# A transposed x, its stick-breaking keys first, and the first four low parts on VectorE

## The chip, the cores and the metric

One Trainium2 chip, 8 NeuronCores, one program on all of them with no exchange between cores. The time is the device time of the slowest core, in microseconds, as the median of several runs. The profile is one execution, read on its slowest core (core 2).

## What is computed

One layer of a hybrid decoder, all in 32-bit floats, with SEQ 512, D 1024, 4 heads of 128 and 256 memory tokens:

```python
h = RMSNorm(x);  kv = RMSNorm(mem) @ w_mem_kv
gdn q|k|v, z, a, b, sb q|k|v, mem q, gates = h @ w_in
A: gated DeltaNet: short causal conv + SiLU on q, k, v; L2-normed q, k; per-head decay;
   chunks of 64 with a triangular solve; state recurrence; gated per-head RMSNorm
B: stick-breaking attention, QK-norm        C: softmax cross-attention into mem, QK-norm
x += (sum_i sigmoid(gate_i) * (branch_i @ W_br_i)) @ W_o
x += relu(RMSNorm(x) @ W_up)^2 @ W_down
```

Each core owns 64 query tokens. It computes keys and values for the whole (zero-padded) context ahead of them, and everything else for its own rows only.

## The kernel before

**Pieces and stages.** `Plan` lists the dense work as stages, each cut into pieces. Context stages (`memk`, `memv`, `ab`, `gdnk`, `gdnv`, `sbk`, `sbv`) multiply weights with all tokens; they take their weights in halves of 1024 columns (512 KB). `high_part` (ScalarE, L969) rounds a half to `w_hi` in fp32r, `low_part` (GpSimd, L551) subtracts to `w_lo`; three halves are in flight (`SPLIT = 3`), the parts of half n+2 are made where half n opens. Each product is three matmuls (L568 to L570): high x high, high x low, low x high. A half of `gdnk`, `gdnv`, `sbk` or `sbv` is 4 pieces, 24 matmuls of 512 columns; one of `memk` or `memv` is 2 pieces, 12 matmuls; every 512-wide stage has 4 halves, `ab` one. Own stages (`gdnq`, `q`, `gate_*`, `z`, `br_*`, `wo`, `up*`, `down*`) multiply the own 64 rows (L643; `gdnq` L615) straight from 1 MB units. `weave` puts own pieces ahead of the halves of some context stages.

**Weights.** SP issues all transfers in one order. Units go to a ring of 3 slots, and once `sbv` is done also to `late_ring` and later to `mixers`. A load waits for the low part or piece that frees its slot, and what is behind it in the queue waits too.

**Order.** `make_timeline` writes one list of steps; every engine walks it and does its share. Before the steps of the recurrence it is written out; then `FILLED` says how many entries of `FILLER` stand ahead of each step of the recurrence.

**Opening.** Six tiles of 128 tokens (2 of mem, 4 of x) arrive with tokens on partitions. Per tile `norm_T`: 8 transposes on TensorE (L670), the gain times PSUM on VectorE (L1279), the high part on ScalarE (L1033), the low part on VectorE (L1288) or GpSimd (L561). `norm_squares` (ScalarE, L1027) sums squares, `norm` (VectorE) makes the root by 12 small steps (`rsqrt`, L1185 to L1191). The factors of x are applied late: `norm_rows` spreads them over a row by one product with ones (L678), ScalarE copies (L1036), VectorE scales `h_own` (L1303) and each evacuation of `gdnk` and `gdnv` (L1202). The order is `memk`, `memv`, `ab`, `gdnk`, `gdnv` (with `q` and two of four `gate_mem` pieces woven in), `gdnq`.

**The middle.** `conv_taps` (VectorE, L1327, three per head and part), `decay_logits` (L1308 to L1317, with functions of ScalarE in the middle of it), `silu` (L1058, L1338), `k_squares` (ScalarE, L1070), `k_sums` (32 one-column matmuls, L703), `k_norms`, `q_scale` (L1373), `q_T` (L1094), `memk_norms` (L1293, L1298) and `memk_T` (L650, L1040).

**Recurrence.** `gdn_gram` and `gdn_beta` per tile of 128 tokens (L797 to L805, L1426 to L1442), then `solve_rows` (L824), `solve` (VectorE, 30 steps, L1466), `inv_T` 0 (L650, waits for L1481), and so on. Fillers before: 16 `sbk` and 16 `sbv` pieces, then `z`, `sbk_sums` (L725), `sbk_norms` (L1380) and the rest.

## Time and profile before

| what | us |
|---|---|
| median of 3 runs | 393.58 (392.51 to 395.75) |
| the profiled execution | 395.76 |
| its span on the slowest core | 393.9 |
| spans of the 8 cores | 384.2 to 393.9 |
| mean granted TensorE clock of the cores | 0.928 to 0.981 |

The span runs from the first to the last instruction. An engine is busy while it executes; a matmul's duration overlaps with that of the next, so the step from one to the next is the cost of one. The chain of waits follows the work that ended last back through what released it.

### The profile page before, as it was taken

Reading aid. Unit: us, or ns where it says so; the run is one execution under the profiler, and the core shown is the slowest. Engines: PE = TensorE matmul, PEld = TensorE weight load, DVE = VectorE, ACT = ScalarE, POOL = GpSimd, SP = SyncE. Lnnn points to the kernel's source line nnn. Section 1 sums busy time; section 2 is a strip of 40 time slices with the busy share of each in tenths; the row PEclk is TensorE's granted clock in tenths of the full one; section 3 lists DMA queues with packets and bytes.
Section 4 is the critical chain, followed back from the end, with each engine's and each line's share of the span. In section 5 each row is a group of like instructions: output and inputs, shape, how many; then the busy total and the mean of one; then the engine's idle time right before and its main releaser. Section 6 shows DMA issues by size and latency. Waiting matters only on the chain.

```text
span 393.9 us, 4527 instructions; the slowest of 8 cores (384.2 to 393.9 us)
## 1 busy us (share of the span) xinstructions
PE 358.6 (91%) x1796; PEld 228.4 (58%) x1796; DVE 180.6 (46%) x373; ACT 110.2 (28%) x177; POOL 65.4 (17%) x33
## 2 busy tenths in 40 slices
PE   0696969999999999899999999999987899999995
PEld 0484836666666287687888777687662233333331
DVE  0678992018744929885842845543434111000100
ACT  2357752422612054352030234512111000000000
POOL 1367860422420031423000000000000000000000
PEclk9997896999997899999998999999999888888887
DMA  7992380266454383203049991831999999999951
GB/s 169 305 328 107 118 307 3 63 227 244 138 217 179 106 319 109 87 19 108 0 135 308 309 383 43 319 108 39 321 315 329 348 349 334 345 336 351 334 229 27
DMA packets 12581, 82.89 MB, mean 210 GB/s; under 512 B 1552, under 2 KB 1680, under 8 KB 3216
## 3 DMA queue, kind: packets, MB, share of 16 engines
q1 hardware_dynamic: 12560, 82.60, 61.2%
q8 instruction: 14, 0.23, 0.2%
q14 instruction: 7, 0.06, 0.1%
HBM read 82.33 MB, written 0.26 MB: 210 GB/s over the span
## 4 chain that ended last, share of the span: by engine, by line
PE 77%; DVE 11%; DMA 4%; issue 3%; ACT 3%; SPq 1%; POOL 1%; DVEq 0%; ACTq 0%
PE dense L643 26%; PE dense L568 7%; PE mixer L652 7%; PE dense L569 7%; PE dense L570 7%; PE mixer L643 4%; DMA ring<-in_stream 4%; PE dense L615 2%; PE mixer L904 2%; PE mixer L887 2%; PE mixer L824 2%; PE mixer L650 2%; DVE slab_G L1441 1%; DVE slab_G L1442 1%; PE mixer L703 1%
## 5 line engine op out<-in xcount | busy, mean ns | idle before, releaser
L551 POOL TENSOR_TENSOR w_lo<-ring,w_hi 128x1024 fp32r<-128x1024 f32 x24 | 59.0, 2461 | 111.0 <-ACT w_hi L969 111.0
L568 PE MATMUL dense<-hT,w_hi 128*128 128x512 f32 x96 | 40.4, 421 | 0.0
L569 PE MATMUL dense<-hT,w_hi 128*128 128x512 f32 x96 | 38.3, 399 | 0.0
L570 PE MATMUL dense<-hT,w_lo 128*128 128x512 f32 x96 | 38.1, 397 | 0.0
L643 PE MATMUL dense<-late_ring,slab_G 128*64 128x512 f32 x136 | 36.9, 701 | 0.0
L969 ACT ACTIVATE w_hi<-ring 128x1024 fp32r<-128x1024 f32 (+1 forms) x25 | 25.5, 1022 | 32.3 <-PE dense L570 19.8
L652 PE MATMUL mixer<-slab_G 128*128 128x128 f32 x192 | 27.6, 295 | 2.3 <-DVE slab_G L1495 2.3
L652 PEld LDWEIGHTS mixer<-slab_G 128*128 128x128 f32 x192 | 24.6, 203 | 7.2 <-issue 4.3
L643 PE MATMUL dense<-mixers,slab_G 128*64 128x512 f32 x104 | 28.1, 701 | 0.3 <-DVE slab_G L1522 0.3
L643 PEld LDWEIGHTS dense<-late_ring,slab_G 128*64 128x64 f32 x136 | 10.8, 156 | 22.8 <-issue 22.8
L568 PEld LDWEIGHTS dense<-hT,w_hi 128*128 128x128 f32 x96 | 18.6, 194 | 9.1 <-issue 5.4
L570 PEld LDWEIGHTS dense<-hT,w_lo 128*128 128x128 f32 x96 | 18.5, 192 | 4.1
L569 PEld LDWEIGHTS dense<-hT,w_hi 128*128 128x128 f32 x96 | 18.5, 193 | 4.0 <-issue 0.5
L1327 DVE SCALAR_TENSOR_TENSOR conv_kv<-mixers,small,conv_kv 128x511 f32<-128x511 f32 (+2 forms) x24 | 19.6, 838 | 0.7 <-DVE mixers L1202 0.2
L670 PE MATMUL mixer<-const,slab_G 128*128 128x128 f32 x48 | 8.2, 325 | 11.9 <-DMA slab_G<-in_mem 11.9
L643 PEld LDWEIGHTS dense<-mixers,slab_G 128*64 128x64 f32 x104 | 8.7, 157 | 17.7 <-issue 17.7
L568 PE MATMUL dense<-w_hi,memT 128*128 128x512 f32 x32 | 14.6, 455 | 4.1 <-POOL w_lo L551 3.5
L643 PE MATMUL mixer<-ring,h_own 128*64 128x512 f32 x64 | 17.2, 663 | 0.7 <-DVE small L1321 0.7
L1533 DVE COPY slab_G<-mixer 128x256 f32<-128x256 f32 x4 | 1.7, 423 | 31.5 <-PE mixer L941 31.5
L1202 DVE TENSOR_TENSOR mixers<-dense,norm_rows 128x512 f32<-128x512 f32 x8 | 5.5, 691 | 19.8 <-PE dense L570 19.8
L670 PEld LDWEIGHTS mixer<-const,slab_G 128*128 128x128 f32 x48 | 6.8, 168 | 13.2 <-issue 9.3
L643 PE MATMUL dense<-late_ring,h_own 128*64 128x512 f32 x56 | 13.7, 604 | 0.0
(265 smaller groups left out, 571.4 us busy)
## 6 DMA issues: line engine op xcount, KB each, us to landing
ring<-in_stream SPq DMA_DIRECT2D x33, 1024.0 KB, 6.5
late_ring<-in_stream SPq DMA_DIRECT2D x27, 1024.0 KB, 12.1
mixers<-in_stream SPq DMA_DIRECT2D x13, 1024.0 KB, 15.5
slab_G<-in_x SPq DMA_DIRECT2D x4, 512.0 KB, 13.6
ring<-in_stream SPq DMA_DIRECT2D x3, 512.0 KB, 6.2
slab_G<-in_mem SPq DMA_DIRECT2D x2, 512.0 KB, 8.6
const<-in_consts SPq DMA_DIRECT2D x1, 680.0 KB, 17.3
x_own<-in_x SPq DMA_DIRECT2D x2, 128.0 KB, 19.3
```

The costliest lines, as they stand in the source:

```text
L551: pool.tensor_tensor(low, raw, high.bitcast(F32), ALU.subtract).then_inc(S["low"], 1)
L568: pe.matmul(dst, lhs[0], rhs[0], start=first, stop=False)
L569: pe.matmul(dst, lhs[0], rhs[1], start=False, stop=False)
L570: return pe.matmul(dst, lhs[1], rhs[0], start=False, stop=last)
L615: ins = pe.matmul(bank[0:QIN, :], h_own[:, kt, :], unit_ap(p["units"][kt // kts], kts)[:, kt % kts, :], start=kt == 0, stop=kt == KT - 1)
L643: ins = pe.matmul(bank[half_rows(half), 0:n], a, w[:, k, half * n:(half + 1) * n], start=first, stop=last)
L650: ins = pe.transpose(dst[:, h, :], lhs[:, h, :], ident)
L652: ins = pe.matmul(dst[:, h, :], lhs[:, h, :], rhs[:, h, :], start=True, stop=True)
L670: ins = pe.transpose(pah[2 * (n % 2) + half][:, k, :], norm_source(n)[:, half, k * P:(k + 1) * P], ident)
L824: ins = pe.matmul(pa[n % 4][:, r * 256:(r + 1) * 256], spread[row // 4][:, row % 4, :], blocks, start=True, stop=True)
L969: act.activation(high, raw, ACT.Copy).then_inc(S["high"], 1)
L1327: ins = dve.scalar_tensor_tensor(out=y[:, tap:], in0=copy[:, 0:SEQ - tap], scalar=conv_c[:, CONV - 1 - tap, H + c:H + c + 1], in1=y[:, tap ...
```

## The change

x and mem also come in transposed by the host (`x_T`, `mem_T`: channels on partitions). `norm_T` is gone. `split_x` k makes the high part of channel tile k of x on ScalarE from `raw_xT` with the gain as scale, and the low part on VectorE; `split_mem` k makes both parts of mem on VectorE. `own_gains` fills `h_own`. The untransposed tiles are loaded still, for the squares. The stages now stand `sbk`, `gdnk`, `ab`, `gdnv` (with `q`), `gdnq`, `memk`; `memv`, all four `gate_mem` and `sbv` are fillers; `sbk_sums` and `sbk_norms` stand in the opening. Half 0 is computed in two parts that follow their loads. The low parts of halves 0 to 3 are on VectorE (`DVE_LOWS = 4`), from half 4 on GpSimd. The decay products go to another bank. `memT` is laid out in memory right behind the ring of weight slots instead of ahead of `conv_kv`.

```diff
+DVE_LOWS = 4
-        self.context_stage("memk", 512, MT, 0)
-        self.context_stage("memv", 512, MT, MT)
-        self.context_stage("ab", P, 1, 0)
-        self.context_stage("gdnk", 512, H, 0)
-        self.context_stage("gdnv", 512, H, 0)
-        self.own_stage("gdnq", 4, KT, 0, whole=True)
-        self.context_stage("sbk", 512, H, 0)
+        self.context_stage("sbk", 512, H, 0)
+        self.context_stage("gdnk", 512, H, 0)
+        self.context_stage("ab", P, 1, 0)
+        self.context_stage("gdnv", 512, H, 0)
+        self.own_stage("gdnq", 4, KT, 0, whole=True)
+        self.context_stage("memk", 512, MT, 0)
+        self.context_stage("memv", 512, MT, MT)
+        self.own_stage("gate_mem", 2, KT, 0)
         self.context_stage("sbv", 512, TT, 0)
...
-        self.weave(["gdnk", "gdnv", "gdnq"], ["q", "gate_mem"], 2)
+        self.weave(["gdnv", "gdnq"], ["q"], 0)
+        self.weave(["memv"], ["gate_mem"], 0)
...
-FILLER = ["sbk"] * 16 + ["sbv"] * 16 + [
-    "z", "own_gram", "sbk_sums", "z", "q_sums", "sbk_norms", "q_norms", "gate_sb", "mem_scores", "gate_sb",
+FILLER = ["gate_mem", "memv", "memv"] * 4 + ["sbv"] * 16 + [
+    "z", "own_gram", "z", "q_sums", "q_norms", "gate_sb", "mem_scores", "gate_sb",
...
-    0, 5, 1, 0, 0, 3, 2, 2, 2, 1, 3,
-    3, 0, 9, 1, 1, 1, 1, 0, 1,
-    0, 1, 2, 1, 0, 1, 3, 1, 0, 0, 0, 0,
+    0, 6, 2, 0, 0, 4, 3, 2, 2, 1, 2,
+    2, 0, 3, 1, 1, 1, 0, 0, 1,
+    0, 1, 1, 1, 0, 1, 3, 1, 0, 0, 0, 0,
...
+    for k in range(4):
+        step("split_x", k)
+    for half in range(KT // 2):
+        dense(H)
+        if half < KT // 2 - 2:
+            step("split_x", 2 * half + 4)
+            step("split_x", 2 * half + 5)
+        elif half == KT // 2 - 2:
+            step("own_gains")
+    dense(H)
+    step("norm_squares", MT, N)
+    step("sbk_sums")
+    dense(H)
     step("norm", MT, N)
...
+    dense(H)
     step("norm_rows")
...
+    step("sbk_norms")
     dense_to("gdnk")
     for j in range(H):
         step("conv_taps", j)
...
+    dense_to("ab")
+    step("norm_squares", 0, MT)
+    dense(3)
+    step("decay_logits")
+    step("norm", 0, MT)
+    for k in range(KT):
+        step("split_mem", k)
     step("silu", 0)
+    dense(5)
+    step("decay_sums")
+    step("k_squares")
     dense_to("gdnv", 2)
     step("q_scale")
-    step("k_squares")
+    step("k_sums")
     dense_to("gdnv")
+    step("k_norms")
     step("q_T")
...
     step("q_rows_T")
+    dense_to("memk")
+    step("memk_norms")
+    for m in range(MT):
+        step("memk_T", m)
...
+            sp.dma_start(small[:, 0:n_par], params).then_inc(S["params_landed"], 16)
+            load_x_T(0)
+            load_part(slice(0, HALF // 2), S["first_part_landed"])
+            load_x_T(1)
+            load_part(slice(HALF // 2, HALF), S["first_half_landed"])
+            load_x_T(2)
+            load_part(slice(HALF, UNIT), landed[0])
+            load_x_T(3)
+            load(1)
+            load_x_T(4)
+            load(2)
+            sp.dma_start(const[:, :], consts[:, :]).then_inc(S["consts_landed"], 16)
+            for n in range(MT, N_NORM, 2):
+                load_norm(n)
+            sp.wait_ge(S["low_first"], 1)
+            load(3)
+            load(4)
+            sp.dma_start(raw_memT, mem_T.rearrange("p (k m) -> p k m", m=N_MEM)).then_inc(S["mem_T_landed"], 16)
+            load_norm(0)
...
+                elif what == "split_x":
+                    k = i[0]
+                    act.wait_ge(x_T_landed[[0, 1, 2, 2, 3, 3, 4, 4][k]], 16)
+                    act.activation(hT[:, 0, k, :], raw_xT[:, k, :], ACT.Copy, scale=g1[:, k:k + 1]).then_inc(S["x_hi"], 1)
+                    if k == 0:
+                        high_part(0)
+                    elif k == 3:
+                        high_part(1)
...
+            def low_part(n):
+                h = HALVES[n]
+                dve.wait_ge(S["high"], n + 1)
+                dve.tensor_tensor(w_lo[:, n % SPLIT, :], slot_ap[slot_of[h["unit"]]][:, h["col"]:h["col"] + HALF],
+                                  w_hi[:, n % SPLIT, :].bitcast(F32), ALU.subtract).then_inc(S["low"], 1)
...
+                elif what == "split_mem":
+                    k = i[0]
+                    dve.wait_ge(S["mem_T_landed"], 16)
+                    high, gain = memT[:, 0, k, :], gm[:, k:k + 1]
+                    link(dve.tensor_scalar(high, raw_memT[:, k, :], gain, None, ALU.mult))
+                    dve.scalar_tensor_tensor(out=memT[:, 1, k, :], in0=raw_memT[:, k, :], scalar=gain, in1=high.bitcast(F32),
+                                             op0=ALU.mult, op1=ALU.subtract).then_inc(S["mem_ready"], 1)
+                elif what == "split_x":
+                    k = i[0]
+                    dve.wait_ge(S["x_hi"], k + 1)
+                    dve.scalar_tensor_tensor(out=hT[:, 1, k, :], in0=raw_xT[:, k, :], scalar=g1[:, k:k + 1],
+                                             in1=hT[:, 0, k, :].bitcast(F32), op0=ALU.mult, op1=ALU.subtract)\
+                       .then_inc(S["x_ready"], 1)
```

## Rows read from the trace of the kernel before

**Rows 1.** The page: span, busy time of each engine, and the group of low parts.

```profile
span 393.9 us, 4527 instructions; the slowest of 8 cores (384.2 to 393.9 us)
...
PE 358.6 (91%) x1796; PEld 228.4 (58%) x1796; DVE 180.6 (46%) x373; ACT 110.2 (28%) x177; POOL 65.4 (17%) x33
...
L551 POOL TENSOR_TENSOR w_lo<-ring,w_hi 128x1024 fp32r<-128x1024 f32 x24 | 59.0, 2461 | 111.0 <-ACT w_hi L969 111.0
```

**Rows 2.** Busy by stretch: stretch, length, busy per engine (count), PEclk, DMA share, GB/s.

```profile
0.00:8.90 8.90, 0.00 (x0) 0.02 (x1) 0.00 (x0) 2.34 (x2) 0.58 (x5) 1.00 0.68 167
...
16.20:31.00 14.80, 14.56 (x72) 11.90 (x72) 11.01 (x20) 6.40 (x10) 6.50 (x3) 1.00 0.99 329
31.00:36.00 5.00, 1.53 (x10) 0.83 (x8) 3.61 (x6) 3.77 (x6) 3.77 (x3) 0.88 0.26 94
34.50:41.30 6.80, 5.26 (x12) 4.14 (x13) 6.11 (x6) 6.80 (x11) 6.80 (x5) 0.52 0.15 20
...
55.90:58.40 2.50, 0.01 (x1) 0.00 (x0) 2.40 (x4) 0.33 (x1) 2.10 (x1) 1.00 0.91 298
...
123.30:130.10 6.80, 6.80 (x20) 2.71 (x19) 4.75 (x20) 0.00 (x0) 0.00 (x0) 0.52 0.15 22
...
208.60:212.00 3.40, 3.40 (x19) 3.40 (x19) 0.69 (x1) 0.00 (x0) 0.00 (x0) 0.54 1.00 320
...
306.60:389.90 83.30, 81.67 (x314) 26.30 (x314) 7.47 (x18) 5.41 (x12) 0.00 (x0) 0.81 0.87 305
```

**Rows 3.** Timeline of the opening: start, us, engine, line, operation, tiles, idle and releaser.

```profile
7.39 1.06 ACT L969 ACTIVATE w_hi<-ring 128x1024 fp32r<-128x1024 f32 x1 [5.37 <-DMA ring<-in_stream]
...
12.31 0.16 DVE L1256 TENSOR_TENSOR small<-small 128x1 f32<-128x1 f32 x1 [12.31 <-DMA small<-in_params]
```

**Rows 4.** Chain of waits, in order of time: start, us of the step, line.

```profile
40.67 0.43 PE dense L569
...
49.82 3.70 PE dense L589 x16
...
90.07 1.87 PE mixer L643 x8
...
128.40 8.02 PE dense L615 x16
...
138.69 0.44 PE mixer L797 x4
...
186.42 0.23 PE dense L568
...
198.69 0.43 PE mixer L650 x4
...
205.31 3.52 PE dense L725 x32
```

**Rows 5.** Timeline of VectorE alone, same columns as rows 3.

```profile
47.92 0.17 DVE L1190 SCALAR_TENSOR_TENSOR small<-small 128x8 f32<-128x8 f32 x1
...
48.53 2.26 DVE L1190 SCALAR_TENSOR_TENSOR small<-small 128x8 f32<-128x8 f32 x1
...
71.11 0.18 DVE L1313 SCALAR_TENSOR_TENSOR small<-small 128x16 f32<-128x16 f32 x1 [3.67 <-ACT small L1049]
...
90.96 11.16 DVE L1327 SCALAR_TENSOR_TENSOR conv_kv<-mixers,small,conv_kv 128x511 f32<-128x511 f32 x12 [0.16 <-DVE mixers L1202]
...
104.11 2.43 DVE L1338 SCALAR_TENSOR_TENSOR conv_kv<-mixers,conv_kv 128x2048 f32<-128x2048 f32 x1 [1.99 <-ACT mixers L1058]
...
127.89 9.00 DVE L1327 SCALAR_TENSOR_TENSOR conv_kv<-mixers,small,conv_kv 128x511 f32<-128x511 f32 x12
...
147.39 0.69 DVE L1436 TENSOR_TENSOR slab_G<-slab_G,mixer 128x512 f32<-128x512 f32 x1 [5.21 <-PE mixer L805]
...
156.28 0.42 DVE L1363 SCALAR_TENSOR_TENSOR q_y<-mixers,q_y 128x256 f32<-128x256 f32 x1 [0.48 <-ACT mixers L1080]
...
197.12 0.69 DVE L1481 TENSOR_TENSOR slab_G<-slab_G,const 128x512 f32<-128x512 f32 x1
```

More of the change, by code:

```diff
@@ L77, in weave @@
             order.append(p)
-            if p["stage"] == stages[-1]:
+            if p["stage"] == stages[-1] and p["last"]:
                 order += moved
@@ L182, in make_timeline @@
     N = MT + TT
-    step("norm_T", 0)
-    step("norm_T", 1)
-    dense(2)
-    step("norm_T", MT)
-    step("norm_squares", 0, MT)
-    step("norm", 0, MT)
-    dense(2)
-    step("norm_T", MT + 1)
-    dense(2)
-    step("norm_T", MT + 2)
-    dense_to("memk")
-    step("norm_T", MT + 3)
-    step("memk_norms")
-    for n in range(MT, N):
-        dense(2)
-        step("norm_squares", n, n + 1)
+    for k in range(4):
[11 more added lines that the diff above has]
+    dense(H)
     step("norm", MT, N)
-    dense_to("ab")
-    for i in range(MT):
-        step("memk_T", i)
-    dense(1)
+    dense(H)
     step("norm_rows")
-    dense(2)
-    step("decay_logits")
-    dense(5)
-    step("decay_sums")
+    step("sbk_norms")
     dense_to("gdnk")
@@ L227, in make_timeline @@
     step("q_rows_T")
+    dense_to("memk")
+    step("memk_norms")
+    for m in range(MT):
+        step("memk_T", m)
     filler = []
-    pieces = {name: iter(plan.pieces_of(name)) for name in ("sbk", "sbv", "z", "gate_sb", "gate_gdn", "br_sb")}
+    pieces = {name: iter(plan.pieces_of(name)) for name in ("memv", "gate_mem", "sbv", "z", "gate_sb", "gate_gdn", "br_sb")}
     for name in FILLER:
@@ L367, in hybrid_layer_core @@
         att = banks[2:4]
+        decay_from = [pa[2][:, 128 * (i + 1):128 * (i + 1) + TT * H] for i in range(2)]
         def heads_of(ap):
@@ L529, in _ @@
                   .then_inc(S["x_own_landed"], 16)
-            for u in range(3, len(UNITS)):
+            for u in range(5, len(UNITS)):
                 load(u)
@@ L570, in product, with first_half @@
                 return pe.matmul(dst, lhs[1], rhs[0], start=False, stop=last)
+            def first_half():
+                for k in range(2):
+                    x_high, x_low = hT[:, 0, k, :], hT[:, 1, k, :]
+                    w_high, w_low = (w[:, 0, k * 512:(k + 1) * 512] for w in (w_hi, w_lo))
+                    for part, (w, a) in enumerate([(w_high, x_high), (w_high, x_low), (w_low, x_high)]):
+                        if part == 0:
+                            pe.wait_ge(S["high" if k else "high_first"], 1)
+                            pe.wait_ge(S["x_hi"], k + 1)
+                        elif part == 1:
+                            pe.wait_ge(S["x_ready"], k + 1)
+                        else:
+                            pe.wait_ge(S["low" if k else "low_first"], 1)
+                        for j in range(H):
+                            ins = pe.matmul(banks[j][:, :], w[:, j * P:(j + 1) * P], a, start=k + part == 0, stop=False)
+                            if k == 1 and part == 2:
+                                ins.then_inc(S["piece_done"], 1)
             def context_piece(p):
@@ L619, in own_piece @@
                 w = unit_ap(p["units"][0], p["kts"])
-                if p["bank"] >= 4 and p["first"]:
-                    pe.wait_ge(S["decay_tok"], 1)
                 if stage.startswith("br_") and p["first"]:
@@ L658, in _ @@
                     p = PIECES[i[0]]
-                    if p["half"] is not None:
+                    if p["half"] == 0:
+                        if p["opens_half"]:
+                            first_half()
+                    elif p["half"] is not None:
                         context_piece(p)
@@ L1012, in evacuate @@
                     act.activation(relu[q % 2], src, ACT.Relu).then_inc(S["up_relu"], 1)
-            for n in range(SPLIT - 1):
-                high_part(n)
             act.wait_ge(S["params_landed"], 16)
```

198 lines of the change are left out of this document (79 added, 119 removed).

## The prediction

> **What bounds the kernel now.** I read the page first: of the span of 393.9 us TensorE is busy 358.6, VectorE 180.6, GpSimd 65.4 [rows 1]. So a change can win only where TensorE waits or runs at its lower clock. The second view, busy time by stretch, says where that is [rows 2]. Nothing runs on it for the first 8.9 us; it waits 3.5 us of the 5 after 31.0; it waits again at 55.9. Behind the wait at 31 the granted clock is 0.52 (the lower level, 1.2 GHz) for 6.8 us, although matmuls run. The same happens at 123.3 and at 208.6, the latter right behind the 32 one-column sums that begin at 205.31 [rows 4]; those at 123.3 are their twin. In 16.2 to 31.0 the transfers run at 329 GB/s and TensorE is busy: the opening is held by engine chains, not bytes. From 306.6 the granted clock is 0.81.
>
> The third view, the chain of waits with its durations, prices TensorE's work [rows 4]: a split-product matmul of 512 columns takes 0.23 us, or 0.43 at the lower clock. A weight half is 24 of them, 5.5 us; one unit of the core's own rows is 1.87; the 32 one-column sums 3.5; `ab` 3.7; `gdnq` 8.0. The first step of the recurrence, `gdn_gram` 0, begins at 138.69 [rows 4].
>
> Up to there, useful work is 288 matmuls (65.5 us), `ab` 3.7, 8 own units 15.0, `gdnq` 8.0, one set of sums 3.5 and some 3.5 of small ones: 99. So 40 us are waits, slow clock and the 48 transposes of the norm. That is what the change aims at.
>
> **The change, part by part.**
> *Start.* The 48 transposes, their gains and copies go; x comes in transposed. The first matmul needs params, the first x tile and a quarter unit: 43 + 262 + 262 KB, as much as the 64 + 512 KB that ScalarE's first split waited for until 7.39 [rows 3]. One more short ScalarE pass gives 8.1. Params are now first in the queue; they landed at 12.3 when they stood fifth [rows 3], and that is the upper bound of the start. Half 0 then takes 24 x 0.23 and, for ten matmuls at the lower clock (0.43 each, as behind the wait at 31 [rows 4]), 2.1 more: end 15.7. Unit 1, with 3.7 MB in all, lands near 7.4 + 3.1 MB / 329 GB/s = 17 us [rows 2, 3]; half 2 needs it at 21.2, with 3 us of splits between. Per half VectorE has two x tiles at 0.69 [rows 5] and one low part, 128x1024: between 0.69 for 512 columns and 2.43 for 2048 [rows 5], an estimate of 1.25. That is 2.6 against TensorE's 5.5: hidden. On GpSimd the same part costs 2.46 [rows 1], also under 5.5, but there it would stretch VectorE's steps; so the place of the first four low parts costs or wins nothing on the path. I add 0.5 for slips: `sbk` ends at 32.6.
>
> *First `gdnk` halves.* Half 4 to 38.1; `sbk_sums` 3.5, moved here, to 41.6; halves 5 and 6 add 10.9. As the sums were followed by the lower clock both times [rows 2] (6.8 us at half speed costs 3.4, 3.4 us costs 1.7), I add 2.7: 55.2. The four ScalarE squares of x and VectorE's root end near 45, ahead of `norm_rows` at 55.2: the wait at 55.9 is gone. `norm_rows` takes 1.0 and its copy 0.6: 56.8.
>
> *The middle, where I see the new wait.* From 56.8 VectorE has this in its own order ahead of `k_sums`: own rows 0.7; `sbk_norms` 2.9 (14 small steps, 0.2 apart [rows 5]); four evacuations of `gdnk` 3.0 (0.69 and a hop [rows 5]); twelve taps 9.0; `decay_logits` 5.0 (3.67 of waiting for ScalarE [rows 5] and seven small steps); `norm` of mem 2.5; `split_mem`, new on VectorE at this place; `silu` 2.4; then ScalarE's square of 2048 columns, 1.9 (twice the 1.06 of [rows 3], which is for 1024), and 0.2 of hops. `split_mem` is 8 x 2 steps of 256 columns. The nearest row is 0.42 for 256 columns with two inputs [rows 5]; the bounds are 0.17 (a tiny step) and 0.69 (512 columns), so 2.7 to 11. I take 0.42 for both steps and a hop: 6.9. The sum is 34.5.
>
> The Trainium skill ("VectorE: DVE Perf Modes", The perf-mode tier table) says that a fp32 scalar multiply with one SBUF source runs at two elements a cycle, and a two-input one at one. By it the first step of each pair would be about 0.28 instead of 0.42, `split_mem` 5.8 instead of 6.9, and the end 1.1 earlier; no row here has such a step alone.
>
> To this comes GpSimd. A root step that takes 0.17 took 2.26 when a low part ran [rows 5], and twelve taps took 11.16 in one place and 9.00 where GpSimd was idle: 2.1 per low part. Four low parts (9 to 12) fall into this stretch, and VectorE is never idle in it but in the 3.7 of waiting. I take three hits, 6.3; bounds 0 and 8.4. So `k_sums` can start at 56.8 + 34.5 + 6.3 = 97.6. TensorE, from 56.2, has ahead of it half 7 5.5, `ab` 3.7, three q units 5.6, three `gdnv` halves 16.4, small ones 0.5: 87.9. It waits 9.7 us, spread over `ab` (its bank is emptied by the late evacuations), `decay_sums` (behind the taps) and `k_sums`. In the kernel before none of this work stood between: the mem half had been split at the start, where VectorE had time.
>
> *To the gram.* `k_sums` 3.5: 101.1. Last q unit and `gdnv` half 7.4 and 2.7 of clock: 111.2. `q_T` waits for VectorE's `q_scale`, 1.5 with its own work; `gdnq` 8.0; `memk` 10.9; 0.8 for its first bank, which `gdnq` holds, and 0.4 for `q_rows_T`: 132.8. Now `memk` is the last stage ahead of the gram, with `memk_norms` and `memk_T` straight behind it, and `gdn_gram` 0 waits for them. In order: ScalarE's copy and square 1.2, reduce 0.7, root 2.5, scaling 0.7, the transposes 0.9, the last copy and hops 1.0: 7.0, with no filler over it. `gdn_gram` 0 starts at 139.8, 1.1 later than before. Of the 40 us of waits and slow clock some 34 are left (8.1 start, 2.1 its clock, 0.5, 2.7 behind the sums, 9.7, 2.7, 1.9 around `q_T` and the first bank of `memk`, 6.1 ahead of the gram), and 7.0 us of work have moved ahead (48 matmuls 10.9 and the sums 3.5 more, four gate units 7.5 less).
>
> *Gram and solve.* Between gram 0 and beta 0 stood five `sbk` pieces, 6.8 us, and VectorE already waited 5.21 for TensorE [rows 5]. Now six pieces stand there, two gate units and four `memv`: 9.2. That is 2.4 more on VectorE's path. The wait before it lowers the clock: 2.7 more. The rest of the grams is VectorE's pace, unchanged. Behind `solve_rows` stood nine `sbv` pieces over the solve; now three, 4.1 us, while VectorE's solve with its first product ends at 197.81 in the trace, 11.4 behind the end of `solve_rows` at 186.4 [rows 4, 5]. TensorE will wait 7.3 there, which costs the end nothing but its clock: `inv_T` began at 198.69 [rows 4], 0.9 behind the product. So gram to `inv_T` is 60.0 - 0.9 + 2.4 + 2.7 = 64.2, and `inv_T` 5.3 later than before.
> *Behind it.* `sbk_sums` is gone from here: 3.5, and its slow stretch (3.4 us at half speed [rows 2]) 1.7. The wait before `inv_T` brings a slow stretch back: 2.7. Net -2.5. The tail has the same order and slots, all released by the same pieces, so it moves as a whole.
>
> **Sum.** +5.3 - 2.5 = 2.8 us on a span of 393.9, which makes 396.7. The profiled run took 395.8 in all, 2.2 above the median of the runs shown (393.6); I put the sum on the median: 396.4, rounded to 396.5.
>
> **Rivals.**
> 1. *GpSimd does not slow VectorE here* (the evacuations from PSUM and the waits take the hits). Then `k_sums` can start at 91.3, the wait there is 3.4 instead of 9.7, and with it goes most of the slow stretch behind it: -6.3 - 2.7, 387.5. For it: 12 taps did take 9.00 once. Against: every low part that met a root in the trace stretched it. It decides from two hits fewer on. This is the one on the other side, faster. Its own range is 384 to 391. 0.30.
> 2. *GpSimd hits everywhere*: the fourth low part, `q_scale` and `memk_norms` too, 2.1 to 2.2 each: +6.5, 403. For it: VectorE has hardly a gap from 57 to 134. 0.16.
> 3. *The start stays tied to params* and comes at 12.3: +4.2, 400.6. Against: one small transfer ahead of all. 0.07.
> 4. *The change only moves waits about*: what the start wins, the middle and the gram take back to the microsecond: 393.6. My sum is 2.8 from it, less than the least sure of its terms. 0.09.
> My forecast has 0.38, its own range 393 to 400.
>
> **How the numbers follow.** Within 1% (389.6 to 397.5) is about what can be told from no change. The forecast gives 0.26 within and 0.12 slower. Rival 1 gives 0.26 faster and 0.04 within, rivals 2 and 3 0.23 slower, rival 4 0.08 within and 0.01 faster. In sum: faster 0.27, within 0.38, slower 0.35. The range takes in most of rival 1's and reaches just past rival 2: 385 to 404. The bounds of `split_mem` (-4.2, +4) lie inside it.
>
> **What would show it.** TensorE's first matmul near 8 and `sbk` done by 33; no wait at `norm_rows`; then waits of TensorE at `ab`, `decay_sums` and above all `k_sums`, 9.7 in sum, released by VectorE or by the ScalarE square behind it; a wait of 6 between the last `memk` matmul and gram 0; one of 7 before `inv_T`; gram 0 near 140. If the waits of the middle sum to under 4, I am wrong on VectorE and the kernel is faster. If `sbk` ends behind 37, the transfers hold the start and it is slower.

## The result, and the profile after

The changed kernel takes 412.81 us (408.25 to 426.11, 9 runs) against 394.66 (392.10 to 399.45, 10 runs) of the kernel before: ratio 1.041, 95% interval 1.033 to 1.049. It is slower by 4%. I had predicted 396.5, no change. In some executions, of the kernel before as of the others, two or more cores are granted a clock of 0.81 over a long stretch; the ratios leave these out as far as they can be told, and three edits, whose first measurement fell on them (411.63, 420.95 and 422.67 against 390.46), are read by their second.

Below, the page of the changed kernel's slowest core, again core 2. It answers to [rows 1].

```profile
span 409.8 us, 4421 instructions; the slowest of 8 cores (399.0 to 409.8 us)
...
PE 358.6 (88%) x1748; PEld 226.2 (55%) x1748; DVE 180.1 (44%) x381; ACT 109.0 (27%) x174; POOL 49.2 (12%) x25
```

TensorE is busy for the same 358.6 us in a span 15.9 us longer. It has 48 matmuls fewer for that busy time, at a mean granted clock of 0.909 instead of 0.928: the time went into waits and into a lower clock, not into work. The busy time by stretch says where it went; columns as in [rows 2].

```profile
34.20:55.80 21.60, 21.60 (x106) 18.27 (x105) 4.97 (x14) 7.51 (x13) 5.07 (x3) 0.92 0.91 290
55.80:100.40 44.60, 37.51 (x147) 23.59 (x145) 34.44 (x68) 17.26 (x26) 10.56 (x4) 0.92 0.38 124
100.40:117.20 16.80, 15.19 (x68) 11.09 (x69) 6.09 (x16) 3.02 (x5) 4.74 (x2) 0.80 0.30 107
...
136.10:147.60 11.50, 2.65 (x11) 1.78 (x11) 9.19 (x21) 3.22 (x6) 1.49 (x1) 0.65 0.30 105
147.60:161.60 14.00, 13.99 (x54) 8.47 (x55) 2.26 (x8) 2.70 (x4) 4.74 (x2) 0.80 0.35 101
...
199.30:218.20 18.90, 11.61 (x53) 9.68 (x53) 12.91 (x38) 4.46 (x7) 0.00 (x0) 0.91 0.00 1
```

The first row is the opening's second part: gapless. From 136.1 to 147.6 TensorE works 2.65 of 11.5 us, and behind it, to 161.6, the clock is 0.80 on the mean. The list of what TensorE waited for (total, times, longest) names the releasers:

```profile
PE dense L595 <- ACT w_hi L977: 9.0, 1, 9.0
PE mixer L673 <- DVE mixers L1330: 8.0, 1, 8.0
PE mixer L673 <- DVE slab_G L1512: 7.3, 1, 7.3
PE mixer L710 <- DVE small L1345: 4.1, 1, 4.1
...
PE dense L666 <- DMA ring<-in_stream: 2.2, 1, 2.2
PE dense L614 <- DVE mixers L1220: 1.7, 1, 1.7
...
PE mixer L717 <- ACT mixers L1088: 1.3, 1, 1.3
```

The 9.0 is the start, ahead of the first matmul. VectorE releases the three longest behind it: the scaled memk ahead of `memk_T` (8.0), the end of the solve (7.3), the decay logits (4.1). Its own timeline, beside [rows 5], says why it was late:

```profile
58.50 2.37 DVE L1204 TENSOR_SCALAR small<-small 128x16 int32<-128x16 int32 x1
...
67.08 13.18 DVE L1358 SCALAR_TENSOR_TENSOR conv_kv<-mixers,small,conv_kv 128x511 f32<-128x511 f32 x12 [0.16 <-DVE mixers L1220]
...
87.47 2.23 DVE L1209 SCALAR_TENSOR_TENSOR small<-small 128x2 f32<-128x2 f32 x1
89.86 0.35 DVE L1303 TENSOR_SCALAR memT<-mixers,small 128x256 fp32r<-128x256 f32 x1
90.25 0.48 DVE L1304 SCALAR_TENSOR_TENSOR memT<-mixers,small,memT 128x256 fp32r<-128x256 f32 x1
...
122.97 17.40 DVE L1358 SCALAR_TENSOR_TENSOR conv_kv<-mixers,small,conv_kv 128x511 f32<-128x511 f32 x12
140.28 1.27 DVE L1325 TENSOR_REDUCE small<-mixers 128x4 f32<-128x512 f32 x2
```

Twelve taps took 9.00 in [rows 5]; here they take 13.18 and 17.40. GpSimd's timeline and the chain of waits, which lists the taps one by one, fit together:

```profile
58.44 2.39 POOL L566 TENSOR_TENSOR w_lo<-ring,w_hi 128x1024 fp32r<-128x1024 f32 x1 [7.21 <-ACT w_hi L985]
68.82 2.85 POOL L566 TENSOR_TENSOR w_lo<-ring,w_hi 128x1024 fp32r<-128x1024 f32 x1 [7.99 <-ACT w_hi L985]
72.33 2.92 POOL L566 TENSOR_TENSOR w_lo<-ring,w_hi 128x1024 fp32r<-128x1024 f32 x1 [0.67 <-ACT w_hi L985]
87.29 2.40 POOL L566 TENSOR_TENSOR w_lo<-ring,w_hi 128x1024 fp32r<-128x1024 f32 x1 [12.03 <-ACT w_hi L985]
```

```profile
67.08 0.76 DVE conv_kv L1358
...
68.65 3.58 DVE conv_kv L1358 x2
72.25 0.76 DVE conv_kv L1358
73.04 3.44 DVE conv_kv L1358 x2
```

The first and the last of these low parts meet the stretched root steps at 58.50 and 87.47, the two between meet the taps. A tap takes 0.76; the pairs that meet a low part take 3.5 instead of 1.5. Four more low parts, from 125.94 to 137.59, met the second twelve.

The order of TensorE over the grams (gram 0 begins at 147.61, beta 0 at 161.40, gram 1 at 175.40, `solve_rows` at 199.04, `inv_T` 0 at 217.63):

```profile
144.77 1.97 PE L673 MATMUL mixer<-const,mixers 128*128 128x128 f32 x8 [7.99 <-DVE mixers L1330]
147.61 1.09 PE L810 MATMUL mixer<-const,small 128*128 128x128 f32 x4 [0.87 <-ACT mixers L1058]
...
161.40 0.60 PE L818 MATMUL mixer<-const,small 128*128 128x128 f32 x4
...
169.07 2.52 PE L666 MATMUL dense<-ring,h_own 128*64 128x512 f32 x8 [2.20 <-DMA ring<-in_stream]
...
175.40 0.60 PE L810 MATMUL mixer<-const,small 128*128 128x128 f32 x4
...
199.04 7.17 PE L837 MATMUL mixer<-slab_G,mixers 128*128 128x256 f32 x32 [1.64 <-DVEq L1475]
...
217.63 1.11 PE L673 MATMUL mixer<-const,slab_G 128*128 128x128 f32 x4 [7.29 <-DVE slab_G L1512]
```

The same points of the kernel before, from the same view of it:

```profile
138.52 0.60 PE L797 MATMUL mixer<-const,small 128*128 128x128 f32 x4
...
146.69 0.60 PE L805 MATMUL mixer<-const,small 128*128 128x128 f32 x4
...
152.60 0.60 PE L797 MATMUL mixer<-const,small 128*128 128x128 f32 x4
...
179.25 7.17 PE L824 MATMUL mixer<-slab_G,mixers 128*128 128x256 f32 x32 [0.40 <-DVEq L1444]
```

So the balance is: gram 0 9.1 us later; from there to `inv_T` 0 70.0 instead of 60.2, 9.8 more (gram 0 to beta 0 13.8 instead of 8.2, beta 0 to gram 1 14.0 instead of 5.9, gram 1 to `solve_rows` 23.6 instead of 26.7, and from there to `inv_T` 0 18.6 instead of 19.4); the rest 3.0 less. The cores differ: on the mean of the eight, gram 0 comes 11.5 later, the way to `inv_T` 0 takes 8.2 more, and the rest 5.5 less.

### The profile page after: what moved, and what is told of

Same layout as the page of the kernel before. It is cut to its first block, busy times and chain, and to the rows that moved or that the text cites. A ratio compares the mean times of both kernels' runs of the same rounds, so it can differ in the third digit from the quotient of the medians.

```text
span 409.8 us, 4421 instructions; the slowest of 8 cores (399.0 to 409.8 us)
## 1 busy us (share of the span) xinstructions
PE 358.6 (88%) x1748; PEld 226.2 (55%) x1748; DVE 180.1 (44%) x381; ACT 109.0 (27%) x174; POOL 49.2 (12%) x25
## 3 DMA queue, kind: packets, MB, share of 16 engines
q1 hardware_dynamic: 13376, 85.75, 64.4%
## 4 chain that ended last, share of the span: by engine, by line
PE 62%; DVE 24%; DMA 5%; ACT 3%; issue 2%; SPq 1%; POOL 1%; DVEq 0%; ACTq 0%
PE dense L666 27%; DVE conv_kv L1358 7%; PE mixer L675 7%; DMA ring<-in_stream 5%; PE dense L577 4%; PE dense L578 4%; PE dense L579 4%; PE mixer L673 2%; PE mixer L917 2%; PE mixer L900 2%; PE mixer L837 2%; DVE mixers L1220 1%; PE mixer L717 1%; DVE small L1209 1%; DVE slab_G L1498 1%
## 5 line engine op out<-in xcount | busy, mean ns | idle before, releaser
L566 POOL TENSOR_TENSOR w_lo<-ring,w_hi 128x1024 fp32r<-128x1024 f32 x20 | 48.6, 2432 | 132.3 <-ACT w_hi L985 132.3
L579 PE MATMUL dense<-hT,w_lo 128*128 128x512 f32 x88 | 35.8, 407 | 0.0
L985 ACT ACTIVATE w_hi<-ring 128x1024 fp32r<-128x1024 f32 (+1 forms) x24 | 24.5, 1020 | 38.3 <-PE dense L579 30.0
L1358 DVE SCALAR_TENSOR_TENSOR conv_kv<-mixers,small,conv_kv 128x511 f32<-128x511 f32 (+2 forms) x24 | 30.0, 1271 | 0.7 <-DVE mixers L1220 0.2
L675 PE MATMUL mixer<-slab_G 128*128 128x128 f32 x192 | 26.1, 283 | 2.3 <-DVE slab_G L1526 2.3
L675 PEld LDWEIGHTS mixer<-slab_G 128*128 128x128 f32 x192 | 23.0, 191 | 7.3 <-issue 4.3
L577 PEld LDWEIGHTS dense<-hT,w_hi 128*128 128x128 f32 x88 | 17.5, 198 | 9.1 <-issue 5.5
L578 PEld LDWEIGHTS dense<-hT,w_hi 128*128 128x128 f32 x88 | 17.4, 198 | 3.7 <-issue 0.2
L666 PE MATMUL dense<-ring,h_own 128*64 128x512 f32 (+1 forms) x72 | 15.7, 567 | 2.2 <-DMA ring<-in_stream 2.2
L577 PE MATMUL dense<-w_hi,memT 128*128 128x512 f32 x32 | 13.8, 431 | 0.7 <-issue 0.7
L577 PE MATMUL dense<-w_hi,hT 128*128 128x512 f32 x32 | 13.8, 433 | 0.0
L666 PE MATMUL dense<-ring,slab_G 128*64 128x512 f32 x48 | 13.4, 703 | 0.0
## 6 DMA issues: line engine op xcount, KB each, us to landing
ring<-in_stream SPq DMA_DIRECT2D x2, 512.0 KB, 13.1
```

Of the source, the lines that this page charges most:

```text
L566: pool.tensor_tensor(low, raw, high.bitcast(F32), ALU.subtract).then_inc(S["low"], 1)
L577: pe.matmul(dst, lhs[0], rhs[0], start=first, stop=False)
L578: pe.matmul(dst, lhs[0], rhs[1], start=False, stop=False)
L579: return pe.matmul(dst, lhs[1], rhs[0], start=False, stop=last)
L666: ins = pe.matmul(bank[half_rows(half), 0:n], a, w[:, k, half * n:(half + 1) * n], start=first, stop=last)
L675: ins = pe.matmul(dst[:, h, :], lhs[:, h, :], rhs[:, h, :], start=True, stop=True)
```

## Experiments

All edits are on the changed kernel unless another is named. A time is compared with that of the kernel before in runs on the same chip, and the difference is what I compare between edits. The base, the early steps, the pieces over the solve, memk first, GpSimd nearly idle, the matmuls in the wait, and the first 387.82 and 393.32 of the combined kernels come from one chip; the others come from chips on which the base was not measured. Profiles are read on one core, and a table at the end of this section has the means of the eight. Line numbers of an edited kernel may be shifted by a few.

**The changed kernel again**, as the base of the others.

> The changed kernel itself, unaltered, on the chip of the runs beside it. Every theory expects the times of its first measurement: cores that keep the clock of 0.95 at 399 to 407 us, the slowest core at about 412.

Measured: 410.55 us against 391.06, +19.5; ratio 1.050 (1.046 to 1.054).

**Early steps on VectorE.**

```diff
     step("norm", MT, N)
+    for k in range(KT):
+        step("split_mem", k)
+    step("sbk_norms")
...
-    step("sbk_norms")
...
-    for k in range(KT):
-        step("split_mem", k)
```

> The split of mem and the norms of the stick-breaking keys move on VectorE from behind the k taps to right behind the root of x, where VectorE stood idle from 48.3 to 57.4. Theory A (the VectorE chain of the middle is what holds TensorE there): the chain loses 6.3 for the split and 2 to 4 for the norms; the wait of 4.1 at the decay sums and 1.3 at the k sums go, k sums start at about 93 instead of 100.4, gram 0 at about 140 instead of 147.6, the time falls by 5 to 8 us. Theory B (what stands between memk and gram 0 holds it, the middle is only passed on): k sums earlier, but the wait ahead of the memk transposes grows by as much, and the time falls by under 2 us.

Measured: 400.87 us, +9.8, ratio 1.026 (1.020 to 1.031). That is 9.7 less than the base. Timeline of TensorE, core 4:

```profile
94.32 3.63 PE L717 MATMUL mixer<-const,mixers 128*128 128x1 f32 x32
...
138.23 1.08 PE L810 MATMUL mixer<-const,small 128*128 128x128 f32 x4 [0.87 <-ACT mixers L1058]
```

On core 4 of the base the same rows stand at 100.85 and 148.13. `k_sums` starts without a wait and runs at full clock, 3.63 instead of 5.26, so 6.5 us grow to 9.9 at gram 0. Theory A holds, and the gain is above its 5 to 8. The wait of 7.5 ahead of `memk_T` is untouched: that is another loss.

**Pieces over the norm chain of memk.**

```diff
-    0, 6, 2, 0, 0, 4, 3, 2, 2, 1, 2,
+    0, 0, 2, 0, 0, 4, 3, 2, 2, 1, 2,
...
     step("memk_norms")
+    dense(6)
     for m in range(MT):
...
+    filler = filler[6:]
```

> The six filler pieces that stood between gram 0 and beta 0 (two of gate_mem, four of memv) move ahead of the memk transposes, so that they run while VectorE makes the norms of memk. Theory B (memk as the last stage ahead of gram 0 leaves its norm chain uncovered, and the pieces behind gram 0 then run at the lower clock with VectorE waiting for them): the wait of 8.0 falls to under 1, the lower clock behind it goes (3 to 5), VectorE's wait of 10.35 behind gram 0 shrinks to under 3; gram 0 starts at about the same time (147), beta 0 at about 150 instead of 161.4, and the time falls by 8 to 12 us, to about 402. Theory A (the VectorE chain is what holds, here too): the wait moves behind gram 0 and the time falls by under 3.

> The six filler pieces over the norm chain of memk, once more, since the first measurement fell where some cores had a lower clock. There the cores that kept theirs ended 8 to 10 us under those of the changed kernel, inv_T began 7 to 8 us earlier. Expected here: 8 to 10 us under the changed kernel, a ratio to the kernel before of 1.025 to 1.03. If the uncovered chain were no loss of its own: 1.045 to 1.05, as the changed kernel.

Measured (second time): 401.97 us against 389.82, +12.2, ratio 1.031 (1.023 to 1.038): 7.3 less than the base, where 8 to 10 was expected. On core 0 gram 0 begins at 151.30 and `inv_T` 0 at 208.46, 57.2 later; on the base's core 0 it takes 67.7. The wait of 8 is gone; in its place TensorE waits 1.8 for the first gate unit to land. Gram 0 comes 2 later than in the base, as the six pieces now stand ahead of it, and `inv_T` 0 comes 9.3 earlier (means of the eight cores). Theory B holds for this part.

**Pieces from the grams over the solve.**

```diff
-    0, 6, 2, 0, 0, 4, 3, 2, 2, 1, 2,
-    2, 0, 3, 1, 1, 1, 0, 0, 1,
+    0, 2, 2, 0, 0, 3, 2, 2, 2, 1, 2,
+    2, 0, 9, 1, 1, 1, 0, 0, 1,
```

> Six of the filler pieces between gram 0 and solve_rows (four ahead of beta 0, one ahead of silu 1, one ahead of gram 1) move over the solve, ahead of inv_T 0, where TensorE waited 7.3. Theory C (the new order of the fillers, and no longer VectorE alone, sets the pace from gram 0 to inv_T): beta 0 follows gram 0 by about 7.5 instead of 13.8, the wait ahead of inv_T goes, gram 0 to inv_T takes about 63 instead of 70.6, and the time falls by 6 to 8 us. Rival (VectorE or the transfers set the pace there too): beta 0 earlier, but VectorE or a late weight unit takes it back by gram 1, and the time falls by under 3 us.

Measured: 406.42 us, +15.4, ratio 1.040 (1.037 to 1.042): 4.1 less, between the two theories. On core 4 beta 0 follows gram 0 by 6.3, the wait ahead of `inv_T` is gone, and from gram 0 to `inv_T` it takes 64.4 instead of 70.6. But core 4 shows it too large: on the mean of the eight cores it is 67.1 instead of 68.5. Gram 1 comes 9.7 sooner behind gram 0, and from gram 1 to `inv_T` 0 8.2 of that are lost again; a wait for a weight unit rises from 1.8 to 3.8 on core 4. So up to `inv_T` 0 the rival is nearer, and where the rest of the 4.1 comes from stays open.

**memk ahead of gdnq.**

```diff
-        self.own_stage("gdnq", 4, KT, 0, whole=True)
         self.context_stage("memk", 512, MT, 0)
+        self.own_stage("gdnq", 4, KT, 0, whole=True)
...
-        self.weave(["gdnv", "gdnq"], ["q"], 0)
+        self.weave(["gdnv", "memk"], ["q"], 0)
...
-    dense_to("gdnq")
+    dense_to("memk")
+    step("memk_norms")
     for j in range(2, H):
         step("conv_taps", H + j)
-    dense(1)
+    dense_to("gdnq")
     step("q_rows_T")
-    dense_to("memk")
-    step("memk_norms")
```

> The memk stage moves ahead of gdnq, the memk norms ahead of the last six v taps on VectorE, and the memk transposes stay behind gdnq: the 8 us of gdnq then lie over the norm chain of memk. Theory B (memk as last stage ahead of gram 0, its chain uncovered): the wait of 8.0 ahead of the memk transposes goes, gram 0 starts at about 139.5 instead of 147.6, the slow clock behind it goes too, and the time falls by 8 to 10 us. Theory A (VectorE, late from the middle on and stretched by GpSimd, sets gram 0 whatever stands in front): gram 0 moves by under 3 us, and so does the time.

Measured: 405.49 us, +14.4, ratio 1.037 (1.034 to 1.040): 5.1 less. Gram 0 is at 146.64 on core 4, 1.5 earlier, and on the mean of the eight cores 2.8 (on the two latest, 6 and 7, 5.6 and 3.9). That is under the 3 of theory A and far from the 8 of theory B, but the time falls by more than A's 3: neither holds in full. The place of the 8 us wait took small ones, GpSimd's low part among them:

```profile
126.36 0.51 PE L576 MATMUL dense<-w_hi,memT 128*128 128x512 f32 x1 [1.80 <-POOL w_lo L565]
...
144.18 1.59 PE L672 MATMUL mixer<-const,mixers 128*128 128x128 f32 x8 [1.39 <-ACT q_y L1093]
```

**GpSimd nearly idle.**

```diff
+                if h["stage"] != "ab":
+                    raw, high, low = raw[:, 0:8], high[:, 0:8], low[:, 0:8]
                 pool.tensor_tensor(low, raw, high.bitcast(F32), ALU.subtract).then_inc(S["low"], 1)
```

> From half 4 on, GpSimd makes only the first 8 of the 1024 columns of each low part (all of ab's); the rest of the low parts is left out, so this kernel does not compute the layer. VectorE, ScalarE and TensorE have exactly the work and the order of the changed kernel. My prediction took 2.1 us for each of three hits in the middle (6.3 in all); its first rival took none. If GpSimd's work is what stretches VectorE: the twelve k taps take 9 instead of 13.2, the twelve v taps 9 instead of 17.4, the root steps of 2.3 become 0.17, k sums start 6 to 8 us earlier, gram 0 8 to 12 us earlier, and the time falls by 8 to 12. If it is not: the same taps stay at 13 and 17, and the time falls by under 2.

Measured: 396.08 us against 390.90, +5.2, ratio 1.015 (1.008 to 1.022): 14.3 less than the base. The kernel leaves out most of the low parts and keeps the order and every step. VectorE, core 4:

```profile
54.61 0.17 DVE L1206 TENSOR_SCALAR small<-small 128x16 int32<-128x16 int32 x1
...
61.01 9.01 DVE L1360 SCALAR_TENSOR_TENSOR conv_kv<-mixers,small,conv_kv 128x511 f32<-128x511 f32 x12 [0.16 <-DVE mixers L1222]
...
108.26 9.01 DVE L1360 SCALAR_TENSOR_TENSOR conv_kv<-mixers,small,conv_kv 128x511 f32<-128x511 f32 x12
```

Both sets of taps take 9.01, the stretched root step 0.17. It is GpSimd, 2.1 us for each low part that meets VectorE. Gram 0 comes 14.0 earlier on the mean of the eight cores, so the whole gain lies ahead of it; I had expected 8 to 12. A wait of 5.2 ahead of `memk_T` stays on core 4: the uncovered chain costs something without GpSimd too.

**Matmuls in the wait.**

```diff
-                    pe.wait_ge(S["head_scaled"], m + 1)
...
+                    for _ in range(0 if m else 30):
+                        pe.matmul(pa[2][:, :], memT[:, 0, 0, 0:P], memT[:, 0, 0:2, :], start=True, stop=True)
+                    pe.wait_ge(S["head_scaled"], m + 1)
```

> 30 matmuls of 512 columns (some 6.9 us at full clock) that nobody reads are put into the wait of 8.0 ahead of the memk transposes, into a bank that is free there; the wait itself stays. Theory D (the lower clock behind that wait is a good part of the loss): the granted clock of the stretch from 139.6 to 153.2 rises from one half to near full, the six pieces behind gram 0 take 9.2 instead of 11.1, and the time falls by 2 to 4 us. Theory B: only the wait counts, what the pieces lose in clock is hidden or small, within 1 us of the changed kernel. If the added matmuls outlast the wait, the time rises by as much.

> The 30 unread matmuls in the wait ahead of the memk transposes once more, now to be compared with runs of the changed kernel whose cores keep their clock (399 to 407 us, slowest about 411). Theory D (the lower clock behind the wait costs): the granted clock from gram 0 to beta 0 is near full, the time 2 to 4 us under the changed kernel. Rival (the clock is taken back later): the stretch behind gram 0 is at full clock, but another stretch later is at the lower one, and the time is the same within 1 us or higher.

Measured (second time): 406.15 us against 390.90, +15.3, ratio 1.041 (1.034 to 1.048): 4.2 less, though the wait stays and TensorE does more. Below, two stretches of core 4, gram 0 to beta 0 and on to gram 1, with the added matmuls and then in the base.

```profile
146.70:157.90 11.20, 11.15 (x53) 6.88 (x54) 2.27 (x8) 2.70 (x4) 4.78 (x2) 1.00 0.45 141
157.90:169.70 11.80, 10.20 (x46) 5.77 (x45) 8.91 (x18) 6.64 (x9) 2.42 (x1) 1.00 0.91 270
```

```profile
148.10:162.00 13.90, 13.87 (x52) 8.29 (x53) 2.27 (x8) 2.70 (x4) 4.73 (x2) 0.79 0.30 85
162.00:174.00 12.00, 10.22 (x45) 5.83 (x44) 8.29 (x17) 5.05 (x6) 2.36 (x1) 1.00 0.87 292
```

The stretch behind gram 0 is at 1.00 instead of 0.79 and 2.7 shorter, and gram 0 itself comes 1.4 earlier. Theory D holds: part of what the wait costs is the clock behind it. The first measurement, 420.95 with ratio 1.079, does not show this gain: `inv_T` 0 comes at 218.5 on the mean of the cores, in the base at 217.6, and behind it it takes 197.4 instead of 185.2, with a granted clock of 0.81 on core 4 from 220 to 320. The first measurement of the pieces over the norm chain, which adds no matmuls, was at 411.63 on that chip; whether the added ones help to bring on that stretch is not shown.

**Low parts of halves 2 and 3 on GpSimd** (`DVE_LOWS = 2`).

> The low parts of weight halves 2 and 3 go back to GpSimd (2.46 us each there instead of about 1.25 on VectorE); halves 0 and 1 stay on VectorE. My theory: TensorE needs 5.5 us a half, so either place is hidden, the end of the stick-breaking keys stays at 34.2 and the time within 1 us. Rival: each x low part of VectorE is stretched by about 2 us while GpSimd works, TensorE waits for x tiles 2 to 5, the keys end 2 to 4 us later and the whole kernel is slower by as much.

> The low parts of halves 2 and 3 back on GpSimd, once more. In the first look at it the four x low parts behind them took 8.67 us instead of 2.8, TensorE waited 2.7 for one, and the sums of the stick-breaking keys began 3 to 4 us later. If that cost stays on the path: the time is 3 to 4 us above the changed kernel. My prediction said 0.

Measured (second time): 415.18 us against 394.48, ratio 1.055 (1.046 to 1.065), not told from the base's 1.050. The opening tells more, VectorE and GpSimd of core 2:

```profile
20.25 8.66 DVE L1309 SCALAR_TENSOR_TENSOR hT<-mixers,small,hT 128x512 fp32r<-128x512 f32 x4 [4.89 <-ACT hT L1047]
```

```profile
19.75 7.94 POOL L566 TENSOR_TENSOR w_lo<-ring,w_hi 128x1024 fp32r<-128x1024 f32 x3 [19.30 <-ACT w_hi L985]
```

Four x parts take 8.66 instead of 2.8, TensorE waits 3.0 for one of them, and `sbk_sums` begins at 40.7 to 44.8 on the eight cores, where the changed kernel had 38.8 to 40.1 in its first profile and 38.0 to 42.1 in the base. Gram 0 comes at 151.6 on the mean, against 147.7 and 149.1. So 2.5 to 3.9 of it are still there at gram 0, though the times do not resolve it.

**All three edits** (early steps; six pieces over the memk chain; three over the solve).

```diff
...
-    0, 6, 2, 0, 0, 4, 3, 2, 2, 1, 2,
-    2, 0, 3, 1, 1, 1, 0, 0, 1,
+    0, 0, 2, 0, 0, 2, 2, 2, 2, 1, 2,
+    2, 0, 6, 1, 1, 1, 0, 0, 1,
...
```

> Three edits on the changed kernel: mem split and stick-breaking norms early on VectorE (9.7 us alone), six pieces over the norm chain of memk, and three more pieces moved from the grams over the solve. Theory (the losses of the changed kernel are these three places, each by itself on the path): gram 0 at about 144 with six pieces already behind it, inv_T at about 197, the time 16 to 20 us under the changed kernel, at or up to 4 us under the kernel before. Rival (they share one cause, so that one gain takes the others with it, or the weight transfers become the bound once TensorE runs earlier): not over 12 us under the changed kernel, still 2% slower than before, with waits for weight units in the profile.

> The three edits together once more, for an interval: 387.8 against 390.9 of the kernel before in the first measurement. Expected: 0.5 to 1% under the kernel before.

Measured: 387.82 us against 390.90, and again 388.82 against 394.48 with ratio 0.995 (0.990 to 1.001). The first is 22.6 less than the base; the three alone sum to 9.7 + 7.3 + 4.1 = 21.1. The third is here with three pieces, not six, so the sums need not agree to the microsecond, but the places are separate: gram 0 comes 6.8 earlier on the mean of the eight cores, and from there to `inv_T` 0 it takes 53.1 instead of 68.5. So the kernel is back at the time of the kernel before, not below it beyond the noise. The longest wait that is left behind the start, core 6:

```profile
PE mixer L675 <- DVE slab_G L1514: 3.2, 1, 3.2
```

**The other cover, combined** (early steps, memk first, six pieces over the solve).

> The same with the other cover: mem split and stick-breaking norms early, memk ahead of gdnq with its norms ahead of the last six v taps, six pieces from the grams over the solve. Theory (the early VectorE steps were what kept the memk-first order from paying, since VectorE reached the memk norms late anyway): gram 0 at about 131 instead of 148, inv_T at about 195, the time 16 to 22 us under the changed kernel. Rival (GpSimd's low parts, which already held the first memk half for 1.8 us, and the taps stretched by them set the pace): 10 to 13 us under the changed kernel, no better than the early steps alone.

Measured: 393.32 us against 390.90, ratio 1.007 (1.003 to 1.011), 17.1 less than the base. Gram 0 comes at 134.3 on core 4, but TensorE then waits 6.3 for a weight unit (5.9 on core 0, 4.3 on core 7). Early enough, it meets the transfers.

**All low parts on VectorE, with the three edits.**

```diff
-DVE_LOWS = 4
+DVE_LOWS = 99
```

(with the form for `ab` added to VectorE's `low_part`, and GpSimd's wait for VectorE's parts gone).

> The three edits together, and all low parts on VectorE, none on GpSimd. A part costs VectorE 1.22 us when it makes it itself, 2.1 to 2.3 when GpSimd makes it beside it. By that sum alone VectorE gains about 1 us for each of the ten parts that meet its chain, and the time falls by 3 to 8 us. Rival (the order decides: a low part then stands in VectorE's own order behind taps and norms that run 10 to 30 us behind TensorE, and TensorE waits for it): waits of TensorE for w_lo of 5 us and more at the halves behind the k taps and the v taps, and a time 5 to 20 us higher. I hold the rival likelier.

Measured: 388.44 us against 394.48, ratio 0.987 (0.977 to 0.997). The rival that I held likelier falls: TensorE waits once for `w_lo`, 2.0. A part takes VectorE 1.23 in its own hands. A gain over the three edits is not shown: the intervals 0.977 to 0.997 and 0.990 to 1.001 overlap, and in the profiles gram 0 comes 2.4 earlier but `inv_T` 0 at 193.8 instead of 193.4.

**The same edit on the changed kernel alone.**

> The changed kernel with one edit: all low parts on VectorE, none on GpSimd. VectorE loses four hits of 2.1 ahead of the k sums and four in the v taps, 16.8 in all, and makes those eight parts itself, 9.8. Theory: about 3.5 of it counts ahead of the k sums and 3.5 in the v taps, the time falls by 5 to 8 us against the 410.6 of the changed kernel. Rival (here, other than with the early steps, VectorE is too late for TensorE's halves): waits of TensorE for w_lo eat the gain, the time is the same within 2.

Measured: 416.03 us against 394.62, ratio 1.061 (1.052 to 1.069): no gain, as the rival has it. The waits of TensorE on core 4:

```profile
PE dense L576 <- DVE w_lo L1282: 7.7, 3, 3.0
```

The taps are back at 9.0 and gram 0 at 142.4, but a low part now stands behind VectorE's late chain. On the mean of the eight cores gram 0 comes 6.9 earlier than in the base, from there to `inv_T` 0 it takes 7.6 more, 6.3 of them between beta 0 and gram 1, and `inv_T` 0 comes at 218.3 instead of 217.6.

**memv ahead of its gate piece, with the three edits; and all together.**

```diff
-        self.weave(["memv"], ["gate_mem"], 0)
+        self.weave(["memv"], ["gate_mem"], 1)
...
-FILLER = ["gate_mem", "memv", "memv"] * 4 + ["sbv"] * 16 + [
+FILLER = ["memv", "memv", "gate_mem"] * 3 + ["memv", "gate_mem", "memv"] + ["sbv"] * 16 + [
```

> The three edits together, and each gate_mem piece behind the memv pieces that it stood ahead of. In the three edits TensorE waits 1.6 us for the first gate unit to land. Theory: that wait goes, the time falls by about 1.5 us. Rival: the unit behind it is late instead, the time is the same within 0.5.

> All together: mem split and stick-breaking norms early, six pieces over the norm chain of memk with the memv pieces ahead of their gate piece, three pieces over the solve, and all low parts on VectorE. The parts measured so far against the kernel before: 0.995 for the three edits, 0.987 (0.977 to 0.997) with all low parts on VectorE. Expected: 0.98 to 0.99 of the kernel before, 383 to 387 us.

Measured: the first, 398.07 us (383.78 to 412.77) against 394.48, can't be read as a time. In its profile the wait for the gate unit is gone, one of 1.4 for VectorE ahead of `memk_T` stands there (core 2), and `inv_T` 0 comes at 193.7 on the mean of the cores, where the three edits have 193.4: the rival holds. With all low parts on VectorE besides: 389.46 against 394.62, ratio 0.987 (0.977 to 0.997), the same as without it.

The means of the eight cores of each profiled execution, worked out from the timelines of TensorE:

| kernel | gram 0 begins | gram 0 to `inv_T` 0 | behind it |
|---|---|---|---|
| before | 136.2 | 60.1 | 193.4 |
| changed | 147.7 | 68.3 | 187.9 |
| changed again (base) | 149.1 | 68.5 | 185.2 |
| early steps | 138.4 | 69.1 | 185.3 |
| pieces over the norm chain | 151.2 | 57.2 | 185.3 |
| pieces over the solve | 149.2 | 67.1 | 183.2 |
| memk ahead of gdnq | 146.3 | 67.3 | 185.3 |
| GpSimd nearly idle | 135.1 | 67.2 | 186.2 |
| matmuls in the wait | 147.9 | 66.3 | 185.2 |
| low parts 2, 3 on GpSimd | 151.6 | 68.8 | 185.1 |
| three edits (first; again) | 142.3; 140.4 | 53.1; 53.0 | 184.0; 185.1 |
| other cover, combined | 134.9 | 66.2 | 185.1 |
| all low parts on VectorE: with the three edits; alone | 138.0; 142.2 | 55.9; 76.1 | 186.6; 188.5 |
| memv first; all together | 139.7; 136.7 | 54.0; 57.9 | 185.2; 187.5 |

## Why the prediction was wrong

The sum went to 396.7 on the profiled span; it was 409.8, 13.1 more: 2.8 in the middle, 0.5 up to the end of `memk`, 4.5 from there to gram 0, 0.5 to beta 0, 5.1 in the rest of the grams, and small terms that cancel. By its steps, all on core 2:

| step | predicted | measured |
|---|---|---|
| first matmul; `sbk` ends; `norm_rows` | 8.1; 32.6; 55.2 | 8.97; 34.2; 55.8, no wait there |
| middle, `k_sums` starts | 97.6 | 100.4 |
| `memk` ends | 132.8 | 136.1 |
| gram 0 behind it | 7.0 | 11.5 |
| gram 0 to beta 0 | +5.1 | +5.6 |
| beta 0 to `solve_rows` | 0 | +5.1 (8.1 - 3.0) |
| wait ahead of `inv_T`; stretch from `solve_rows` | 7.3; -0.9 | 7.3; -0.8 |
| behind `inv_T` | -2.5 | -3.0 |

- *The middle*: right in kind, mis-sized by one hit. The chain of VectorE is what holds TensorE (9.7 us came back when two steps left it), GpSimd does stretch it, at the 2.1 that I took. But four low parts met it, not three: 4.2 in the taps, 2.2 and 2.1 in two roots, 8.5 instead of 6.3. TensorE's waits at the three places named came to 7.1 instead of 9.7, as its own part took longer, 37.5 instead of 31.7, at a granted clock of 0.92. `split_mem` took 6.3, not 6.9.
- *"In order ... 7.0, with no filler over it"*, the first step that failed. I priced the chain from the end of `memk` and took it that VectorE would be free. It was in the v taps until 140.3, with four hits, 17.4 instead of 9.0; the norms began 4.2 us behind `memk` instead of 1.2, and from there to gram 0 it took 7.3, not 5.8, on a slow clock. I had counted GpSimd's hits up to `k_sums` and stopped there. Rival 2, hits everywhere, was nearest to the mechanism, and I gave it 0.16; but it too put them on `q_scale` and `memk_norms`, and not on the v taps, where they held up the gram.
- *"The rest of the grams is VectorE's pace, unchanged"*, the second. I looked at the six pieces ahead of beta 0 and not at the other six up to gram 1, where four had stood: two gate units and four `memv` at 9.2 by my own prices, a late unit, 2.2, and a stretch at the lower clock behind it. On the mean of the eight cores gram 0 to `inv_T` 0 took 68.3; I had 64.2. That six pieces moved over the solve gave back only 1.5 of it says that the count of the pieces is not the whole cause; the rest stays open.
- *"The place of the first four low parts costs or wins nothing"*: wrong on the opening. On GpSimd halves 2 and 3 cost 3.0 of waiting, since they stretch VectorE's x parts, and gram 0 came 2.5 to 3.9 later. I wrote that stretching down and did not price it. In the time of the whole kernel it is not resolved.
- The slow clock behind waits was priced 2.7 each; the one behind the wait of 8 is worth 4.2 by the times, and 3.5 at `inv_T` 0 on the mean of the cores.
- *Behind `inv_T` 0*: -2.5 against -3.0 on core 2 is in part luck. Both of these cores ended on a long stretch at 0.81 (83 us before, 88 after); on the mean of the eight cores it is -5.5.
- Rival 1 (GpSimd does not slow VectorE) is refuted: with GpSimd nearly idle the taps fell from 13.2 and 17.4 to 9.0.

What the change wins is there: the wait at the norm, the 48 transposes, the gapless opening. It was lost again because it moved the mem half, its split, norms and fillers to where VectorE has no time: with these placed otherwise (the three edits) the time is that of the kernel before.

The Trainium skill ("VectorE: DVE Perf Modes", The perf-mode tier table) made the one-source step of `split_mem` the shorter one. The rows agree: 0.35 against 0.48 for the two-input step at 256 columns. The 0.28 that I estimated from it was too short, and my 0.42 was too high for the first and too low for the second.

## What to carry to other kernels

Price a step by when its engine reaches it, not by when its input is ready: list each engine's own order from the last point where it was idle up to the wait in question. Where a stage moves to stand last ahead of a recurrence, its tail of norms needs filler over it, and fillers that get longer must be recounted for every gap. GpSimd is no free helper while VectorE is on the path: a part costs VectorE 2.1 us there and 1.2 in its own hands. Taking it over is not a gain by itself: with VectorE early it changed nothing that the runs resolve, and with VectorE late TensorE waited 7.7 for the parts. And read more than one core: core 4 alone made one edit look worth 6.2 us between gram 0 and `inv_T` 0, where the mean of the eight has 1.5.
